# Score bias in an eight-core attention layer: two narrow matmuls in different rows of the array in place of two full ones

## The chip, the cores and the metric

The kernel runs on the 8 cores of one Trainium2 chip. Cores 2b and 2b+1 share batch element b: each takes every second group of 128 tokens as its own queries and outputs, and computes keys and values for all 4096 tokens of its batch element. The cores don't exchange anything. The metric is the device time of the slowest core in microseconds (us). Three runs of the kernel before took 4225.99, 3879.38 and 3720.32 us (median 3879.38).

## The reference, cut to what matters

A decoder layer: normalise x, project it, run two attention branches with 8 heads of 128 each, gate and mix them, project, then a second gated step and a final normalisation. The parts that the change touches are the scores of both branches:

```python
# FoX: causal, with a forget gate that is added to the logits
c = lax.cumsum(logf, axis=2)
logits = jnp.einsum('bhqd,bhsd->bhqs', q_c, k).astype(jnp.float32) * scale
logits = logits + (c_c[..., None] - c[:, :, None, :])
logits = jnp.where(mask[None, None], logits, -jnp.inf)
w = jax.nn.softmax(logits, axis=-1)

# MoBA: each query sees its own block of 256 keys (causal)
# and the 3 past blocks with the largest q . mean(k_block)
_, top_idx = lax.top_k(gscore, n_sel)
mask = (kpos <= t_c[...]) & v_c[...]
logits = jnp.where(mask, logits, -jnp.inf)
```

The kernel computes scores transposed, with keys on the partitions and queries along the free dimension. What must be added to them is then, for FoX, one number per query (the query's c; the key's c comes in as the bias of the exponential) and, for MoBA, one number per query and block of 256 keys (zero or a large negative number).

## The kernel before, in words

The work has an x stage (normalise and transpose 4096 tokens, project the first head), a loop over 16 heads (0 to 7 FoX, 8 to 15 MoBA), and a last part that mixes, projects and normalises. In the profile below the head loop's attention lies between 270 and 3000 us.

**A head.** The tensor engine projects K, Q and V of the head and then runs `attention(a)` (L739): 40 steps, one for each pair of a tile t of 512 queries and a block i of 256 keys (i from 0 to 4t+3). A block has two halves w = 0, 1 of 128 keys. Step n of the loop issues `scores(a, n+1)`, then five matmuls of 512 columns from a filler (`fill_groups`, L699: the projections of the gates), then `values(a, n)` (L735). The scalar engine computes the exponential of a score pair (`probabilities`, L1057, L1059 for FoX and L1062 for MoBA), the vector and gpsimd engines sum the results for the softmax denominator, and `values` multiplies them with V. At the end of a tile the vector engine closes it (L1323, L1328) before the next tile's values may start. Score pairs go in turn to two psum tensors of two banks each, `psS0` and `psS1`; half w lies in bank w.

**The scores.** For each half `scores` issues a matmul of K with Q (L716), a matmul that adds the row (L720), and, in the last four blocks of a tile, one that adds a triangle (L723). In those four blocks only the columns from c0 = 128(i - 4t) on are computed, so their widths are 512, 384, 256 and 128 columns. The row is added by multiplying `biasM`, 128 partitions of which rows 0 to 15 hold the MoBA choice of this head and rows 32 to 39 the FoX sums of the 8 heads, with one column of the identity matrix, repeated 128 times. That is a matmul with 128 rows of contraction of which one counts. MoBA's tile 0 has no such row, since all its past blocks are chosen. Only the last instruction of `scores` signals the scalar engine.

**Who writes biasM.** Gpsimd clears it once (L899). In the x stage the vector engine's `cumulate` (L1187) writes the FoX rows for one quarter of the queries at a time (L1211, four times). For each MoBA head the scalar engine's `choice` (L1028) copies the choice out of psum, in two halves (L1032), while the tensor engine does the last part of the V projection (`project_v`, L616); `scores` waits for the second half's signal.

**The order of the work** is written out by hand in five programs, one for each engine, with semaphores between them. The sync and gpsimd engines' queues issue the transfers; nothing of them is at the lines that are changed. Other matmuls with fewer than 128 rows or columns exist in the x stage (`forget`, L624: 8 columns of weights; `turn_forget`, L634: 8 rows) and in MoBA's `turn_choice` (L686: 16 columns of weights). L596 is the transposition of x in the x stage, for which the vector engine's L1178 makes the normalised tokens.

Of the kernel before, what the change touches and what calls it, by code (L numbers as in the profile page):

```python
# [9 lines left out]
BF16 = mybir.dt.bfloat16  # L10
I32 = mybir.dt.int32
AF = mybir.ActivationFunctionType
ALU = mybir.AluOpType
# [8 lines left out]
NEG = -30000.0  # L22
# [6 lines left out]
ROOT_HD = math.sqrt(HD)  # L29
# [16 lines left out]
def is_fox(a):  # L46
    return a < NH
# [18 lines left out]
def ring_order():  # L66


    table, frees = {}, []
    count = {"act": 0, "dve": 0, "fill": 0}  # L70

    def use(key, engine):
        table[key] = len(frees)
        count[engine] += 1
        frees.append((engine, count[engine]))

    for u in range(10):
        if u >= 3 and u % 2 == 1:
            use(("fT", (u - 3) // 2), "dve")
        if 1 <= u <= 8:  # L80
            use(("f", u - 1), "act")
            use(("K", 0, u - 1), "act")
            use(("V", 0, u - 1), "act")
    for a in range(NA):
        qk = "act" if is_fox(a) else "dve"
        if a > 0:
            for u in range(8):
                use(("K", a, u), qk)
                if u == 1:
                    use(("den", a - 1, 3), "dve")  # L90
        for t in range(4):
            use(("Q", a, t), qk)
        if a > 0:
            for u in range(8):
                use(("V", a, u), "act")
                if not is_fox(a) and u == 3:
                    use(("gs", a), "dve")
                if not is_fox(a) and u == 6:
                    use(("selT", a, 0), "act")
                    use(("selT", a, 1), "act")  # L100
        for f in range(12):
            if f in DEN_BEFORE:
                use(("den", a, DEN_BEFORE[f]), "dve")
            if FILLS[f][0] == "Z":
                table[("F", a, f)] = len(frees)
                frees.append(("fill", 12 * a + f + 1))
            else:
                use(("F", a, f), "act")
    use(("den", NA - 1, 3), "dve")
    return table, frees  # L110


def build_program():
# [41 lines left out]
    def sb(name, shape, dt):  # L155
        return es.enter_context(nc.sbuf_tensor(name, list(shape), dt))
# [7 lines left out]
    identb = sb("identb", [128, 128], BF16)  # L164
# [11 lines left out]
    def carve(nwords):  # L176
        a = top[0]
        assert a + nwords <= AR_W, (a, nwords)
        top[0] = a + nwords
        return arena[:, a:a + nwords]  # L180

    def bfv(ap):
        return ap.bitcast(BF16)
# [3 lines left out]
    R = [es.enter_context(nc.psum_tensor("psR%d" % i, [128, 512], F32)) for i in range(3)]  # L187
# [30 lines left out]
    biasM = bfv(carve(1024))  # L218
    negc = carve(256).rearrange("p (w i h) -> p w i h", w=2, h=8)
    l0 = top[0]  # L220
    lf = [carve(512)[0:8, :] for _ in range(2)]
# [46 lines left out]
    RING, FREED_BY = ring_order()  # L268
# [96 lines left out]
    def at(key):  # L365

        return RING[key] + 1
# [17 lines left out]
    def half_tile(u):  # L385

        return u % 2, u // 2
# [176 lines left out]
    def tensor_program(e):  # L564
# [140 lines left out]
        def scores(a, n):  # L705
            N = 40 * a + n
            t, i = STEPS[n]
            c0 = max(0, i - 4 * t) * 128
            diag = i >= 4 * t
            masked = is_fox(a) or t > 0  # L710
            pS = S[N % 2]
            if N >= 2:
                e.wait_ge(a_P, N - 1)
            for w in range(2):
                q0 = t * 512
                ins = e.matmul(pS[:, w, c0:512], lhsT=K[:, i, w, :], rhs=Q[:, q0 + c0:q0 + 512],  # L716
                               start=True, stop=not masked)
                if masked:
                    row = 32 + a if is_fox(a) else i
                    ins = e.matmul(pS[:, w, c0:512], lhsT=identb[:, row:row + 1].broadcast_to([128, 128]),  # L720
                                   rhs=biasM[:, q0 + c0:q0 + 512], start=False, stop=True)
                if diag:
                    ins = e.matmul(pS[:, w, c0:c0 + 128], lhsT=identb[:], rhs=tri[:, w, :], start=False, stop=True,  # L723
                                   skip_group_check=True)
            ins.then_inc(pe_S, 1)
# [13 lines left out]
        def attention(a):  # L739
            fill = fill_groups(a)  # L740
            scores(a, 0)
            for n in range(40):
                if n + 1 < 40:
                    scores(a, n + 1)
                for _ in range(PER_STEP):
                    next(fill, None)
                if n == 0:

                    e.wait_ge(a_bank, freed(("V", a, 7)))
                values(a, n)  # L750
# [31 lines left out]
        for n in range(16):  # L782
            e.wait_ge(d_wab[n % 3], 16 * (n // 3 + 1))
            for tt in range(4):
                for which in (1, 0):
# [14 lines left out]
                    for c in range(8):  # L800
                        ch = 8 * which + c
                        if n == 0 and tt == 0 and ch != chunk_of(NA - 1):
                            e.wait_ge(d_gtl[ch], 16)
                        ins = e.matmul(FIRST[u % 7], lhsT=wabr[n % 3][:, ch, :],  # L804
                                       rhs=GTr[:, ch, tt * 512:(tt + 1) * 512], start=(c == 0), stop=(c == 7))
# [146 lines left out]
    def scalar_program(e):  # L952
# [75 lines left out]
        def choice(a, half):  # L1028

            key = ("selT", a, half)  # L1030
            e.wait_ge(pe_bank, at(key))
            e.activation(out=biasM[0:16, 512 + half * 768:512 + (half + 1) * 768],  # L1032
                         in_=R[RING[key] % 3][:].bitcast(BF16)[0:16, 0:768], func=AF.Copy, scale=NEG * ROOT_HD).then_inc(a_bank, 1)

        def tanh(a, f):
# [29 lines left out]
        for a in range(NA):  # L1065
            if is_fox(a):
                if a > 0:
                    for u in range(8):
                        empty_k(a, u)
                for t in range(4):  # L1070
                    empty(("Q", a, t), Q[:, t * 512:(t + 1) * 512])
            if a > 0:
                for u in range(8):
                    empty_v(a, u)
                    if not is_fox(a) and u == 6:
                        choice(a, 0)
                        choice(a, 1)
            if 1 <= a <= 4:
                tables(a)
            if a == 0:  # L1080
                e.wait_ge(v_bank, freed(("fT", 3)))
            for n in range(40):
                probabilities(a, n)
                for f in range(12):
                    if FILL_END[f] == n - 1:
                        tanh(a, f)

        for n in range(16):
            e.wait_ge(p_mix, 4 * (n + 1))
            e.dma_start(out=MT_s[:, :, n, :].rearrange("t p k -> p t k"),  # L1090
                        in_=mix[n % 2].rearrange("p (t k) -> p t k", k=128)).then_inc(d_mts[n % 2], 16)
# [37 lines left out]
        for t in range(16):  # L1129
# [8 lines left out]
            if t == 0:  # L1138
# [3 lines left out]
                         func=AF.Copy).then_inc(a_h2T, 1)  # L1142
# [18 lines left out]
    def vector_program(e):  # L1161
        steps = [0]

        def step(ins):

            ins.then_inc(v_step, 1)
            steps[0] += 1
            e.wait_ge(v_step, steps[0])
# [18 lines left out]
        def cumulate(tt):  # L1187


            lc = [lf[w].rearrange("p (c k) -> p c k", k=128) for w in range(2)]  # L1190
            e.wait_ge(a_lf, 2 * (tt + 1))
            for w in range(2):
                for k in range(4):
                    ins = e.tensor_tensor_scan(out=lc[w][:, k, :], data0=rst[:, 0:128], data1=lc[w][:, k, :], initial=0.0,
                                               op0=ALU.mult, op1=ALU.add)
            step(ins)
            tot = [lc[w][:, :, 127] for w in range(2)]
            step(e.tensor_tensor(out=s4, in0=tot[0], in1=tot[1], op=ALU.add))
            step(e.tensor_tensor_scan(out=inc4[tt % 2], data0=rst[:, 0:4], data1=s4,
                                      initial=(0.0 if tt == 0 else inc4[(tt - 1) % 2][:, 3:4]), op0=ALU.mult, op1=ALU.add))  # L1200
            step(e.tensor_tensor(out=exc4, in0=inc4[tt % 2], in1=s4, op=ALU.subtract))
            for w in range(2):
                step(e.scalar_tensor_tensor(out=off4[w], in0=tot[1 - w], scalar=rst[:, 128 + w:129 + w], in1=exc4,
                                            op0=ALU.mult, op1=ALU.add))
            for w in range(2):
                e.tensor_tensor(out=lc[w], in0=lc[w], in1=off4[w].unsqueeze(2).broadcast_to([8, 4, 128]),
                                op=ALU.add).then_inc(v_c, 1)
            e.wait_ge(v_c, 2 * (tt + 1))
            if tt == 0:
                e.wait_ge(p_setup, 1)  # L1210
            e.tensor_scalar(out=biasM[32:40, tt * 512:(tt + 1) * 512], in0=lf[1], scalar1=-ROOT_HD, scalar2=None,  # L1211
                            op0=ALU.mult).then_inc(v_chat, 1)

# [7 lines left out]
        for g in range(32):  # L1221
# [6 lines left out]
            if u >= 3 and u % 2 == 1 and g % 4 == 1:  # L1228
                keep_forget((u - 3) // 2)
        empty_x(31)  # L1230
        cumulate(3)
        keep_forget(3)

# [129 lines left out]
        for a in range(NA):  # L1363
            if a > 0:
                close(a - 1, 3)
            if not is_fox(a):
                m = a - NH
                for u in range(8):
                    w, tt = half_tile(u)
# [202 lines left out]
```

## Time and profile before

| | |
|---|---|
| profiled execution, time | 3723.6 us |
| its span on the slowest core (core 7) | 3722.0 us |
| spans of the 8 cores | 3700.0 to 3722.0 us |
| tensor engine, matmuls busy | 3420.4 us (92%) |
| tensor engine, weight loads busy | 1873.3 us (50%) |
| vector / scalar / gpsimd busy | 1659.5 / 1232.2 / 1082.8 us |
| mean granted clock of the tensor engine | 0.967 (core 7) |
| L716, 1280 matmuls / L720, 1216 matmuls, busy | 438.7 / 424.0 us |

The profile is of one execution. Matmuls overlap one another in the pipeline, so their busy times add up to more than the time they take; the distance from one start to the next is what a matmul costs in a train. PE is the tensor engine's matmul, PEld its weight load, DVE the vector engine, ACT the scalar engine, POOL gpsimd.

### The profile page before, as it was taken

The page shows a single profiled execution, that of the slowest core. Times are in us where ns is not written, and L with a number is a line of the kernel's source. Part 1 is how long each engine was busy: PE and PEld are TensorE (multiplying, and loading weights), DVE is VectorE, ACT ScalarE, POOL GpSimd, SP SyncE. Part 2 cuts the span into 40 slices and gives each one's busy share as a digit, 9 for nine tenths or more (in the row PEclk, how much of TensorE's full clock was granted, in tenths as well). Part 3 has the DMA queues.
Part 4 walks back from the last instruction along what each step waited for, and adds up shares of the span by engine and source line. Part 5 has one row for each costly group of instructions (what it writes and reads, how often), then busy time and mean ns, then how long its engine had stood idle before and what let it go on. Part 6 is the DMA issues. An engine that isn't in the chain of part 4 may idle for free.

```text
span 3722.0 us, 64234 instructions; the slowest of 8 cores (3700.0 to 3722.0 us)
## 1 busy us (share of the span) xinstructions
PE 3420.4 (92%) x23104; PEld 1873.3 (50%) x23104; DVE 1659.5 (45%) x2192; ACT 1232.2 (33%) x1980; POOL 1082.8 (29%) x940
## 2 busy tenths in 40 slices
PE   4679779696969999999999999999999999999998
PEld 3444536353544664646465564646465544444443
DVE  4435151423333425165646555565646544333333
ACT  5545142423333425242232414132231400133333
POOL 0005041323223325142332415142332533222222
PEclk8789989898989999999999999999999999999999
DMA  6422311222222112223323232322323466612221
GB/s 188 147 77 49 54 34 31 43 41 43 43 42 39 35 38 48 45 60 82 93 48 107 56 86 63 93 74 68 101 52 94 135 205 197 220 63 97 91 93 74
DMA packets 122662, 302.38 MB, mean 81 GB/s; under 512 B 43464, under 2 KB 69968, under 8 KB 111184
## 3 DMA queue, kind: packets, MB, share of 16 engines
q1 hardware_dynamic: 67216, 196.45, 15.8%
q0 software_dynamic: 19808, 76.65, 12.5%
q10 hardware_dynamic: 35328, 25.17, 2.1%
q8 instruction: 192, 3.15, 0.3%
q14 instruction: 118, 0.97, 0.1%
HBM read 320.87 MB, written 80.22 MB: 108 GB/s over the span
## 4 chain that ended last, share of the span: by engine, by line
PE 82%; DVE 6%; ACT 4%; DMA 4%; issue 3%; POOL 0%; DVEq 0%; ACTq 0%; SPq 0%; POOLq 0%
PE psR L699 15%; PE psR L605 13%; PE psR L616 12%; PE psO L735 6%; PE psS L716 6%; PE psS L720 6%; PE psS L814 6%; PE psS L804 3%; PE psO L856 3%; PE psR L856 3%; DMA arena<-pos_all 2%; PE psR L804 2%; PE psR L667 1%; PE psR L624 1%; DMA arena<-CS_s 1%
## 5 line engine op out<-in xcount | busy, mean ns | idle before, releaser
L929 POOL TENSOR_TENSOR arena<-arena 128x512 f32<-128x512 f32 (+3 forms) x576 | 762.9, 1324 | 450.6 <-ACT arena L1059 231.5
L699 PE MATMUL psR<-hT,arena 128*128 128x512 bf16 x3072 | 775.4, 381 | 0.0
L605 PE MATMUL psR<-hT,arena 128*128 128x512 bf16 x3072 | 675.6, 381 | 16.2 <-DVE arena L1266 15.9
L1315 DVE TENSOR_TENSOR arena<-arena 128x512 f32<-128x512 f32 (+3 forms) x576 | 399.6, 694 | 500.2 <-ACT arena L1059 254.9
L605 PEld LDWEIGHTS psR<-hT,arena 128*128 128x128 bf16 x3072 | 299.7, 98 | 385.7 <-issue 35.9
L735 PE MATMUL psO<-arena 128*128 128x512 bf16 (+3 forms) x1280 | 342.5, 349 | 160.9 <-ACT arena L1059 134.8
L616 PE MATMUL psR<-arena,hT 128*128 128x128 bf16 x8192 | 474.5, 221 | 1.1 <-DVE arena L1266 0.5
L616 PEld LDWEIGHTS psR<-arena,hT 128*128 128x128 bf16 x8192 | 470.1, 99 | 6.3 <-issue 2.4
L699 PEld LDWEIGHTS psR<-hT,arena 128*128 128x128 bf16 x3072 | 292.1, 98 | 335.2 <-issue 32.1
L716 PE MATMUL psS<-arena 128*128 128x512 bf16 (+3 forms) x1280 | 438.7, 348 | 1.1 <-ACT arena L985 1.1
L720 PE MATMUL psS<-arena,identb 128*128 128x512 bf16 (+1 forms) x1216 | 424.0, 351 | 0.0
L1062 ACT ACTIVATE arena<-psS 128x1024 bf16<-128x1024 f32 (+1 forms) x320 | 285.9, 896 | 388.5 <-PE psS L720 228.8
L886 POOL DMA_DIRECT2D arena<-w_main x96 | 52.3, 546 | 1091.2 <-PE psR L605 658.5
L996 ACT ACTIVATE arena<-psR 128x512 bf16<-128x512 f32 x128 | 76.5, 598 | 758.5 <-PE psR L616 758.5
L1057 ACT ACTIVATE arena<-psS,arena 128x512 bf16<-128x512 f32 (+1 forms) x320 | 199.5, 623 | 339.7 <-PE psS L720 107.1
L735 PEld LDWEIGHTS psO<-arena 128*128 128x128 bf16 x1280 | 120.4, 98 | 326.6 <-issue 195.2
L1334 DVE RECIPROCAL arena<-psR 128x512 f32<-128x512 f32 x64 | 214.5, 3351 | 43.1 <-PE psR L667 43.1
L1312 DVE CAST arena<-arena 128x512 f32<-128x512 bf16 x64 | 27.5, 429 | 441.4 <-ACT arena L1059 273.0
L948 POOL TENSOR_TENSOR arena<-arena 128x512 f32<-128x512 f32 x64 | 110.0, 1727 | 391.9 <-DVE arena L1476 391.9
L814 PE MATMUL psS<-hT,arena 128*128 128x512 bf16 x960 | 212.1, 379 | 0.3 <-DVE arena L1413 0.3
L1059 ACT ACTIVATE arena<-psS,arena 128x512 bf16<-128x512 f32 (+1 forms) x320 | 197.3, 617 | 0.0
L716 PEld LDWEIGHTS psS<-arena 128*128 128x128 bf16 x1280 | 125.8, 98 | 120.0 <-issue 3.2
(129 smaller groups left out, 3189.2 us busy)
## 6 DMA issues: line engine op xcount, KB each, us to landing
arena<-x_all SPq DMA_DIRECT2D x48, 1024.0 KB, 5.0
arena<-w_main POOLq DMA_DIRECT2D x96, 512.0 KB, 6.1
arena<-CS_s SPq DMA_DIRECT2D x96, 512.0 KB, 4.0
SG_s<-arena SPq DMA_DIRECT2D x128, 128.0 KB, 1.9
arena<-SG_s SPq DMA_DIRECT2D x16, 1024.0 KB, 8.1
out<-arena ACTq DMA_DIRECT2D x16, 1024.0 KB, 3.9
WO_s<-w_o POOLq DMA_DIRECT2D x16, 512.0 KB, 12.1
PG_s<-w_pg POOLq DMA_DIRECT2D x16, 512.0 KB, 14.0
```

Source lines behind the costliest of these rows:

```text
L605: ins = e.matmul(pk[:], lhsT=wb[:, c, :], rhs=hT[w][:, c, tt * 512:(tt + 1) * 512], start=(c == 0), stop=(c == NCH - 1))
L616: ins = e.matmul(pk[:, t4 * 128:(t4 + 1) * 128], lhsT=hT[w][:, c, i * 128:(i + 1) * 128], rhs=wb[:, c, :], start=(c == 0 and t4 == 0), sto ...
L699: ins = e.matmul(pk[:], lhsT=wb[:, c, :], rhs=hT[1][:, c, tt * 512:(tt + 1) * 512], start=(c == 0), stop=(c == NCH - 1))
L716: ins = e.matmul(pS[:, w, c0:512], lhsT=K[:, i, w, :], rhs=Q[:, q0 + c0:q0 + 512], start=True, stop=not masked)
L720: ins = e.matmul(pS[:, w, c0:512], lhsT=identb[:, row:row + 1].broadcast_to([128, 128]), rhs=biasM[:, q0 + c0:q0 + 512], start=False, stop ...
L735: ins = e.matmul(O[:, c0:512], lhsT=V[:, i, w, :], rhs=PT[N % 3][:, w, c0:512], start=(i == 0 and w == 0), stop=(i == 4 * t + 3 and w == 1 ...
L814: ins = e.matmul(BANKS[b], lhsT=mxt[t % 2][:, c, :], rhs=WOr[:, c, b * 512:(b + 1) * 512], start=(c == 0), stop=(c == NCH - 1))
L856: ins = e.matmul(BANKS[4 + 2 * (b % 2)], lhsT=h2T[:, c, :], rhs=PGr[:, c, b * 512:(b + 1) * 512], start=(c == 0), stop=(c == NCH - 1))
L929: e.tensor_tensor(out=accP[:, c0:512], in0=accP[:, c0:512], in1=PT[N % 3][:, 0, c0:512], op=ALU.add).then_inc(p_acc, 1)
L1062: e.activation(out=PT[N % 3][:, :, c0:512], in_=S[N % 2][:, :, c0:512], func=AF.Exp, scale=QSCALE).then_inc(a_P, 1)
L1315: e.tensor_tensor(out=acc[:, c0:512], in0=acc[:, c0:512], in1=PT[N % 3][:, 1, c0:512], op=ALU.add).then_inc(v_acc, 1)
L1334: e.reciprocal(out=accD[tile % 2], in_=R[RING[key] % 3][:]).then_inc(v_bank, 1)
```

## The change

The row is kept at two places of `biasM`. FoX's rows are written to partitions 0 to 7 as well as 32 to 39, MoBA's to partitions 32 to 47 as well as 0 to 15. For half w, the bias matmul uses only the 8 or 16 partitions from 32w on, of both `biasM` and the identity. The loops are split so that both score matmuls come first, then both bias matmuls, then both triangles.

```diff
--- before.py
+++ after.py
@@ -711,15 +711,20 @@
             pS = S[N % 2]
             if N >= 2:
                 e.wait_ge(a_P, N - 1)
+            q0 = t * 512
             for w in range(2):
-                q0 = t * 512
                 ins = e.matmul(pS[:, w, c0:512], lhsT=K[:, i, w, :], rhs=Q[:, q0 + c0:q0 + 512],
                                start=True, stop=not masked)
-                if masked:
-                    row = 32 + a if is_fox(a) else i
-                    ins = e.matmul(pS[:, w, c0:512], lhsT=identb[:, row:row + 1].broadcast_to([128, 128]),
-                                   rhs=biasM[:, q0 + c0:q0 + 512], start=False, stop=True)
-                if diag:
+            if masked:
+
+                nrow, row = (8, a) if is_fox(a) else (16, i)
+                for w in range(2):
+                    r0 = 32 * w
+                    ins = e.matmul(pS[:, w, c0:512],
+                                   lhsT=identb[r0:r0 + nrow, r0 + row:r0 + row + 1].broadcast_to([nrow, 128]),
+                                   rhs=biasM[r0:r0 + nrow, q0 + c0:q0 + 512], start=False, stop=True)
+            if diag:
+                for w in range(2):
                     ins = e.matmul(pS[:, w, c0:c0 + 128], lhsT=identb[:], rhs=tri[:, w, :], start=False, stop=True,
                                    skip_group_check=True)
             ins.then_inc(pe_S, 1)
@@ -1030,6 +1035,8 @@
             key = ("selT", a, half)
             e.wait_ge(pe_bank, at(key))
             e.activation(out=biasM[0:16, 512 + half * 768:512 + (half + 1) * 768],
+                         in_=R[RING[key] % 3][:].bitcast(BF16)[0:16, 0:768], func=AF.Copy, scale=NEG * ROOT_HD)
+            e.activation(out=biasM[32:48, 512 + half * 768:512 + (half + 1) * 768],
                          in_=R[RING[key] % 3][:].bitcast(BF16)[0:16, 0:768], func=AF.Copy, scale=NEG * ROOT_HD).then_inc(a_bank, 1)
 
         def tanh(a, f):
@@ -1208,6 +1215,7 @@
             e.wait_ge(v_c, 2 * (tt + 1))
             if tt == 0:
                 e.wait_ge(p_setup, 1)
+            e.tensor_scalar(out=biasM[0:8, tt * 512:(tt + 1) * 512], in0=lf[1], scalar1=-ROOT_HD, scalar2=None, op0=ALU.mult)
             e.tensor_scalar(out=biasM[32:40, tt * 512:(tt + 1) * 512], in0=lf[1], scalar1=-ROOT_HD, scalar2=None,
                             op0=ALU.mult).then_inc(v_chat, 1)
 
```

## Rows read from the trace of the kernel before

**Rows 1.** The page's busy times: us (share of the span) x instructions.
```profile
PE 3420.4 (92%) x23104; PEld 1873.3 (50%) x23104; DVE 1659.5 (45%) x2192; ACT 1232.2 (33%) x1980; POOL 1082.8 (29%) x940
```
**Rows 2.** The page's chain of waits that ended last, by engine and line.
```profile
PE 82%; DVE 6%; ACT 4%; DMA 4%; issue 3%; POOL 0%; DVEq 0%; ACTq 0%; SPq 0%; POOLq 0%
PE psR L699 15%; PE psR L605 13%; PE psR L616 12%; PE psO L735 6%; PE psS L716 6%; PE psS L720 6%; PE psS L814 6%; PE psS L804 3%; PE psO L856 3%; PE psR L856 3%; DMA arena<-pos_all 2%; PE psR L804 2%; PE psR L667 1%; PE psR L624 1%; DMA arena<-CS_s 1%
```
**Rows 3.** Waits of TensorE: line, whom for, us in total, times, longest.
```profile
PE psO L735 <- ACT arena L1059: 134.8, 26, 36.8
PE psS L596 <- DVE arena L1178: 98.3, 21, 21.8
```
**Rows 4.** Busy by stretch: us, each engine's busy (x), clock, DMA share, GB/s.
```profile
270.00:3000.00 2730.00, 2550.76 (x18322) 1432.79 (x18321) 1279.36 (x1695) 901.16 (x1399) 889.30 (x800) 0.97 0.27 63
```
**Rows 5.** Timeline, two steps of head 3: start us, us, engine line op.
```profile
903.42 0.38 PE L716 MATMUL psS<-arena 128*128 128x512 bf16 x1
903.63 0.38 PE L720 MATMUL psS<-arena,identb 128*128 128x512 bf16 x1
903.85 0.38 PE L716 MATMUL psS<-arena 128*128 128x512 bf16 x1
904.07 0.38 PE L720 MATMUL psS<-arena,identb 128*128 128x512 bf16 x1
904.28 1.24 PE L699 MATMUL psR<-hT,arena 128*128 128x512 bf16 x5
905.97 0.59 PE L735 MATMUL psO<-arena 128*128 128x512 bf16 x2 [0.45 <-ACT arena L1059]
```
**Rows 6.** TensorE's groups by form: L720's matmuls, xcount, busy us, mean ns.
```profile
L720 PE MATMUL psS<-arena,identb 128*128 128x512 bf16 x880 | 333.7, 379 | 0.0
...
L720 PE MATMUL psS<-arena,identb 128*128 128x384 bf16 x112 | 36.5, 326 | 0.0
...
L720 PE MATMUL psS<-arena,identb 128*128 128x256 bf16 x112 | 31.7, 283 | 0.0
...
L720 PE MATMUL psS<-arena,identb 128*128 128x128 bf16 x112 | 22.1, 222 | 0.0
```
**Rows 7.** Timeline, a train of V projection matmuls of 128 columns.
```profile
1724.81 1.89 PE L616 MATMUL psR<-arena,hT 128*128 128x128 bf16 x31
```
**Rows 8.** The page's group of weight loads of L605: xcount, busy us, mean ns.
```profile
L605 PEld LDWEIGHTS psR<-hT,arena 128*128 128x128 bf16 x3072 | 299.7, 98 | 385.7 <-issue 35.9
```
**Rows 9.** Timeline at four places where the form of the matmul changes.
```profile
46.60 0.38 PE L624 MATMUL psR<-hT,wfb 128*8 128x512 bf16 x1
46.91 0.17 PEld L596 LDWEIGHTS psS<-identb,arena 128*128 128x128 bf16 x3 [0.43 <-issue]
...
161.12 0.31 PE L596 MATMUL psS<-identb,arena 128*128 128x128 bf16 x1
161.36 0.28 PEld L634 LDWEIGHTS psR<-ident,arena 8*128 8x128 f32 x2 [0.20 <-issue]
...
258.46 0.20 PE L634 MATMUL psR<-ident,arena 8*128 8x8 f32 x1
258.59 0.11 PEld L605 LDWEIGHTS psR<-hT,arena 128*128 128x128 bf16 x2
258.60 0.60 PE L605 MATMUL psR<-hT,arena 128*128 128x512 bf16 x2
...
1726.48 0.22 PE L616 MATMUL psR<-arena,hT 128*128 128x128 bf16 x1
1726.63 0.28 PE L686 MATMUL psR<-identb,arena 128*16 128x128 bf16 x2
```
**Rows 10.** The two lines that gain a copy, and TensorE's wait beside one.
```profile
L1211 DVE TENSOR_SCALAR arena<-arena x4: 416/416/418, 91.8 to 258.0; 8x512 bf16<-8x512 f32 x4
...
L1032 ACT ACTIVATE arena<-psR x16: 783/783/783, 1727.3 to 2891.4; 16x768 bf16<-16x768 bf16 x16
...
156.44 1.49 PE L596 MATMUL psS<-identb,arena 128*128 128x128 bf16 x16 [3.22 <-DVE arena L1178]
```

## The prediction

> **What bounds the kernel now.** I read the page's busy times first: TensorE is busy for 92% of the span and VectorE, the next engine, for 45% [rows 1]. The chain of work that ended last agrees: 82% of it is TensorE, and the two lines that the change touches, L716 and L720, hold 6% each [rows 2]. The list of TensorE's waits tells how much room there is. Its largest entry, 134.8 us before the value products L735, is 26 waits of which the longest is 36.8 us; the next, 98.3 us, lies in the transposition of x ahead of any attention [rows 3]. In the stretch that holds all attention, 270 to 3000 us, TensorE is busy for 2550.8 of 2730 us at a mean granted clock of 0.97 [rows 4]. So time that the score matmuls gain or lose is gained or lost by the kernel, unless it falls just ahead of one of those waits.
>
> Then one step of the attention loop. A full step issues score, bias, score, bias, 0.21 to 0.22 us from one start to the next (903.42, .63, .85, 904.07, 904.28); the five filler matmuls take 1.24 us from the first start to the last end with 0.38 for one, so (1.24-0.38)/4 = 0.215 each; the loads of the weights don't show between them [rows 5]. The next step shows the room: 0.45 us of waiting for ScalarE at 905.97 before the values of a new tile. What is measured is a train of 0.216 us for 512 columns; the durations of 379 ns overlap and aren't costs. For 128 columns the train is (1.89-0.22)/30 = 0.056 us [rows 7]; 384 and 256 columns lie between, at 0.163 and 0.110.
>
> **The change part by part.** (a) *What runs side by side.* The bias matmuls are 880 of 512 columns and 112 each of 384, 256 and 128 [rows 6], so 440 full pairs and 56 of each narrow width, 608 in all. Before, a pair takes two trains. After, the two members lie in different quarters of the array's rows and write different banks. If they overlap wholly, one train goes: 440 x 0.216 + 56 x (0.163 + 0.110 + 0.056) = 95.0 + 18.4 = 113.4 us.
>
> (b) *What a pair costs at its two ends.* Around a pair the array changes from 128 rows to 32 and back. The trace of before has such changes, in the stages where a matmul uses 8 rows or 8 or 16 columns [rows 9]. At 46.60 a matmul of 512 columns of the narrow form starts, and the next, of full form, starts at 46.91, with its load at 46.91 too: 0.31 where the train is 0.216, so 0.096 more. At 1726.48 the last full matmul of 128 columns starts, and the first of the other form at 1726.63: 0.149 where the train is 0.056, so 0.093 more. The change of rows itself, with 8 rows, shows at 161.12 (half clock) as 0.24 where that train is 0.107, with TensorE's load row naming 0.20 us of "issue" ahead of it, and at 258.46 to 258.60 on the way back as 0.136. All agree: the next load starts only after what runs has left the array, whichever dimension changes. In the way back at 258.60 the second matmul follows after 0.226 instead of 0.216, so I add 0.010 there for weights that weren't loaded ahead. A pair pays 0.096 + 0.096 + 0.010 = 0.202 us, and 608 of them 122.8 us. The bounds of one change are 0.073 (0.136 less the 0.063 at which those 8-row matmuls follow one another) and 0.136 (0.24 less 0.107, at half clock); most attention runs near full clock, so I take 0.096. The Trainium skill says the same as a rule, and against the change: in "TensorEngine Tiling (Array Packing)", Tiling Modes, going from one tiling mode to another, unlike going from tile to tile, drains the engine. By that rule the count of changes matters and not that of tiles, which is how the 608 x 2 above is counted; the trace agrees, with 0.31 for 0.216.
>
> (c) *How late the second member starts.* Nothing in the trace runs two matmuls side by side, so this is bounded. Below: after a change two loads lie within 0.11 us at 258.59 where one takes 0.098 [rows 8, 9], so the second starts some 0.01 after the first. Above: it starts when the first has streamed, a full train, and (a) is nothing. Between them lies 0.056, the closest at which any load and matmul here follow another [rows 7]. The second member's load goes to rows that the first doesn't use, and a full-array matmul already starts 0.01 after its own load (258.59, 258.60), so I take 0.02, near the row of the two loads; 608 x 0.02 = 12.2 us. The Trainium skill, "TensorE: Matmul & The Clock Gate", Part 3, gives about 4 ns between the starts of tiles in different row groups. By that figure this term would be 2.4 us and the sum some 10 us lower; no row here shows it.
>
> (d) *Order.* The two score matmuls now precede both biases and the two triangle matmuls follow. Nothing waits between: the only signal is on the last instruction, as before, and ScalarE reads both halves after it. Zero; keeping them apart would need more changes of mode, and they are grouped so that each step has two.
>
> (e) *Second copies.* VectorE gains four operations of 0.416 us in the x stage [rows 10]. TensorE waits there for VectorE's L1178 (3.22 us at 156.44), so three of the four may lie on the path, 1.2 us; the fourth, at 258.0, has TensorE's 15.7 us of projections beside it. Below it costs nothing, above 1.7. ScalarE gains 16 copies of 783 ns, two a head in the last eight heads [rows 10]. They run beside the last V projection, whose 64 matmuls of 128 columns take 64 x 0.056 = 3.6 us; all four copies take about 3.0. Zero; without that cover at most 16 x 0.78 = 12.5 us. No DMA is added or moved.
>
> (f) *What waits absorb.* Of the pairs, those directly ahead of the wait at the start of a tile (as at 905.97) are full ones, three a head, with a balance near zero by (a) to (c). Nothing is taken off.
>
> The sum: -113.4 + 122.8 + 12.2 + 1.2 = **+22.8 us**. A full pair comes to 0.202 + 0.02 - 0.216 = +0.006 us, a pair of 128 columns to 0.202 + 0.02 - 0.056 = +0.166: the full ones break even and the 168 narrow ones lose. The profiled execution took 3723.6 us (span 3722.0), so **3746 us**. Of the three runs shown 3720.3 is beside this one; the median, 3879.4, is 4.2% above the work that the trace shows, and I forecast against the profiled one.
>
> **The rivals.** *They don't overlap* (slower). If the second member's load, or the array's output, waits for the first, each pair keeps both trains and pays both changes: 608 x 0.202 = 122.8, with (e) 3723.6 + 124 = **3848 us**, 3.3% slower. Its place is the second bias matmul. It decides over 2% (74.5 us) from 0.105 us between the two starts: (74.5 - 9.4 - 1.2)/608. For it speaks that no row shows any overlap; against it, that loads already run under matmuls everywhere and that the banks differ. Chance 0.20; 0.02 more for changes at their upper bound with a lag of 0.056.
>
> *Changes to or from this form are cheap* (faster). If the 32-row form needn't drain, a pair saves a whole train: 3723.6 - 113.4 + 12.2 + 1.2 = **3624 us**, 2.7% faster. For over 2% some 0.080 of the 0.096 to 0.106 must go at both ends. Against it stand the 8-row rows at 161.12 and 258.46. Chance 0.07. If only one end is cheap, 608 x 0.1 = 61 less: 3685, within 2%; chance 0.06.
>
> *The change doesn't do what it says*: the two are issued as full-array matmuls with fewer rows. Then no mode changes and nothing overlaps: 3724 + 1 = **3725 us**. Against it: the 8-row loads of L634 behave as a form of their own. Chance 0.05.
>
> **How the numbers follow.** The forecast has 0.60; its own range, with a lag of 0.005 to 0.056 and the small terms, is 3725 to 3772. Of the within-2% cases there are also the 0.05 and the 0.06. For 8 in 10 the range must take in the serial case: 3700 to 3855. Under it lie the cheap changes. A measurement of this kernel tells about 2% from no change; faster by more 0.07, within 0.71, slower by more 0.22.
>
> **What would show it.** In a full step, from the last score matmul to the first filler: (b) right if the first bias starts 0.31 after the last score, and the filler 0.31 after the second bias, and wrong at 0.22; (c) by the distance of the two bias starts, 0.02 against 0.22; (a) and the sum by the step from values to values, which stays within 0.03 us in a full step and grows some 0.17 in the step of 128 columns. TensorE's waits for ScalarE should be as before. The forecast is wrong if either distance differs by over 0.1 us or if the granted clock in attention moves.

## The result and the profile after

The changed kernel takes 1.0039 times the time of the kernel before, with a 95% interval of 1.0021 to 1.0057: against the profiled execution of 3723.6 us that is 14.5 us more (7.8 to 21.2). Ratios here leave out the executions, some of every kernel's, that are several per cent longer at a lower granted clock on one die, which are also why the median of all six runs of before, 3747.0 us, is above that of after, 3738.7; the other five of after lie between 3736.7 and 3738.9 us. The forecast was 22.8 us more, or 0.61%: the right direction, under 2% as forecast, and a size just outside the interval. The time lies in the range of 3700 to 3855 us.

The page after, busy times and waits of TensorE (line, whom for, us in total, times, longest):

```profile
PE 3437.0 (92%) x23104; PEld 1770.5 (47%) x23104; DVE 1661.2 (44%) x2196; ACT 1246.3 (33%) x1996; POOL 1084.9 (29%) x940
...
PE psO L740 <- ACT arena L1066: 137.3, 28, 37.5
PE psS L596 <- DVE arena L1185: 99.1, 21, 22.5
```

Against [rows 1, 3] nothing seems to have happened: TensorE is busy for 92% before and after and waits for the same two causes, 137.3 for 134.8 and 99.1 for 98.3 us. A matmul's recorded 379 ns reach 163 beyond its train of 216, so TensorE counts as busy while it drains, and the change must be read from starts. Here are the score parts of two steps after: a full one of head 6, and the one of 128 columns of head 3 (timeline: start, us from the first start to the last end, engine, line). L716 is the score, L723 the bias, L728 the triangle, L699 the filler. They answer to [rows 5] and [rows 7]:

```profile
1440.06 0.59 PE L716 MATMUL psS<-arena 128*128 128x512 bf16 x2
1440.59 0.39 PE L723 MATMUL psS<-arena,identb 8*128 8x512 bf16 x2
1440.91 1.25 PE L699 MATMUL psR<-hT,arena 128*128 128x512 bf16 x5
...
907.54 0.28 PE L716 MATMUL psS<-arena 128*128 128x128 bf16 x2
907.74 0.23 PE L723 MATMUL psS<-arena,identb 8*128 8x128 bf16 x2
907.90 0.28 PE L728 MATMUL psS<-tri,identb 128*128 128x128 bf16 x2
```

Two L723 of 512 columns now end 0.39 us after the first began, where one alone takes 0.386: they run side by side. The second score matmul starts at 1440.06 + 0.216 = 1440.28, the biases at 1440.59, so the way in, from a full matmul to the narrow form, takes 0.31; the way out, to the filler, is 1440.91 - 1440.59 = 0.32. From the first score to the filler are 0.85 us, for 0.86 in [rows 5]: a draw. In the narrow step two scores and two biases take 907.90 - 907.54 = 0.36, where four trains of 0.056 are 0.22. In the trace's full resolution the two biases start 3 or 4 ns apart in all 608 pairs; in the full pairs the way in is 0.312 (median) and the way out 0.317.

Because the attention loop is so regular, its steps can be compared one by one. Take the distance from one `values` to the next, the median over the eight heads of a kind (FoX or MoBA) and the six cores whose records are complete, and of this after less before, in ns. The width is that of the scores issued in the step:

```
step (tile, block)          FoX    MoBA
full width                  -4.5   -4.5
384 / 256 / 128 columns     +49 / +102 / +155, both (MoBA's tile 0: 0, no pair)
first block of tiles 1-3   -100   -101
(2, 4), fp32 denominator    +87    +87
sum of all steps of a head +910   +600
```

The first step of the FoX heads, of 256 columns, has +152 here: in heads 1 to 4 it follows a long wait and scatters by up to 0.7 us in every kernel, and in heads 0 and 5 to 7 it is +102. Eight heads of each kind make 12.1 us. Of the 14.5 that is all but 2.4, and the interval is wider than that. The granted clock from 270 to 3000 us is 0.97 as before.

### The profile page after: what moved, and what is told of

It reads as the page before. It is cut to its first block, busy times and chain, and to the rows that moved or that the text cites. A ratio compares the mean times of both kernels' runs of the same rounds, so it can differ in the third digit from the quotient of the medians.

```text
span 3737.4 us, 64254 instructions; the slowest of 8 cores (3722.7 to 3737.4 us)
## 1 busy us (share of the span) xinstructions
PE 3437.0 (92%) x23104; PEld 1770.5 (47%) x23104; DVE 1661.2 (44%) x2196; ACT 1246.3 (33%) x1996; POOL 1084.9 (29%) x940
## 4 chain that ended last, share of the span: by engine, by line
PE 81%; DVE 7%; DMA 5%; ACT 4%; issue 3%; POOL 0%; DVEq 0%; ACTq 0%; SPq 0%; POOLq 0%
PE psR L699 17%; PE psR L616 12%; PE psR L605 11%; PE psO L740 6%; PE psS L716 6%; PE psS L819 5%; PE psS L723 5%; PE psS L809 3%; PE psO L861 3%; PE psR L861 3%; DMA arena<-pos_all 2%; PE psR L809 2%; PE psR L667 1%; PE psS L728 1%; DMA arena<-CS_s 1%
## 5 line engine op out<-in xcount | busy, mean ns | idle before, releaser
L699 PE MATMUL psR<-hT,arena 128*128 128x512 bf16 x3072 | 780.0, 383 | 0.0
L605 PE MATMUL psR<-hT,arena 128*128 128x512 bf16 x3072 | 675.5, 381 | 14.7 <-DVE arena L1274 14.5
L1323 DVE TENSOR_TENSOR arena<-arena 128x512 f32<-128x512 f32 (+3 forms) x576 | 391.5, 680 | 516.3 <-ACT arena L1066 265.7
L740 PE MATMUL psO<-arena 128*128 128x512 bf16 (+3 forms) x1280 | 342.5, 349 | 158.8 <-ACT arena L1066 137.3
L605 PEld LDWEIGHTS psR<-hT,arena 128*128 128x128 bf16 x3072 | 299.8, 98 | 384.1 <-issue 34.1
L699 PEld LDWEIGHTS psR<-hT,arena 128*128 128x128 bf16 x3072 | 261.7, 98 | 321.6 <-issue 115.8
L716 PE MATMUL psS<-arena 128*128 128x512 bf16 (+3 forms) x1280 | 340.6, 348 | 1.1 <-ACT arena L990 1.1
L1064 ACT ACTIVATE arena<-psS,arena 128x512 bf16<-128x512 f32 (+1 forms) x320 | 199.5, 623 | 346.4 <-PE psS L728 111.0
L740 PEld LDWEIGHTS psO<-arena 128*128 128x128 bf16 x1280 | 120.5, 98 | 324.8 <-issue 193.6
L1320 DVE CAST arena<-arena 128x512 f32<-128x512 bf16 x64 | 27.6, 431 | 435.6 <-ACT arena L1066 270.1
L723 PE MATMUL psS<-arena,identb 8*128 8x512 bf16 (+3 forms) x1216 | 219.0, 357 | 0.0
L1066 ACT ACTIVATE arena<-psS,arena 128x512 bf16<-128x512 f32 (+1 forms) x320 | 197.4, 617 | 0.0
L716 PEld LDWEIGHTS psS<-arena 128*128 128x128 bf16 x1280 | 122.3, 98 | 118.9 <-issue 4.9
```

The lines of the kernel that those rows point to most:

```text
L605: ins = e.matmul(pk[:], lhsT=wb[:, c, :], rhs=hT[w][:, c, tt * 512:(tt + 1) * 512], start=(c == 0), stop=(c == NCH - 1))
L699: ins = e.matmul(pk[:], lhsT=wb[:, c, :], rhs=hT[1][:, c, tt * 512:(tt + 1) * 512], start=(c == 0), stop=(c == NCH - 1))
L723: ins = e.matmul(pS[:, w, c0:512], lhsT=identb[r0:r0 + nrow, r0 + row:r0 + row + 1].broadcast_to([nrow, 128]), rhs=biasM[r0:r0 + nrow, q0 ...
L740: ins = e.matmul(O[:, c0:512], lhsT=V[:, i, w, :], rhs=PT[N % 3][:, w, c0:512], start=(i == 0 and w == 0), stop=(i == 4 * t + 3 and w == 1 ...
L1323: e.tensor_tensor(out=acc[:, c0:512], in0=acc[:, c0:512], in1=PT[N % 3][:, 1, c0:512], op=ALU.add).then_inc(v_acc, 1)
```

## The experiments

**Only the order.** `order_only` keeps the full matmuls and writes no copies:

```diff
             for w in range(2):
-                if masked:
-                    ins = e.matmul(pS[:, w, c0:512], lhsT=identb[:, row:row + 1].broadcast_to([128, 128]), ...)
+            if masked:
...
+                for w in range(2):
+                    ins = e.matmul(pS[:, w, c0:512], lhsT=identb[:, row:row + 1].broadcast_to([128, 128]), ...)
...
```

> The matmuls of before, all with 128 rows, no second copies, but in the new order: both score matmuls, both biases, both triangles. Theory A: nothing changes, ratio 1.000 within 0.1%, all steps as before, tile starts too. Rival B (the order costs or gives something): ratio 1.002 to 1.004, or the tile starts shorten by 0.10 us here as well.

No ratio was taken; the slowest core's span is 3724.2 us for 3722.0. The steps are as before to 2 ns, save the first of the FoX heads, the one that scatters, at 11, and sum to 0.1 us. The order alone is worth nothing that the steps show.

**No overlap.** `same_rows` puts both biases of a pair into the same rows:

```diff
-                    r0 = 32 * w
+                    r0 = 0
```

> The changed kernel with both bias matmuls of a pair in the same rows (0 to 7 or 0 to 15), so they can't lie side by side; the changes of form are the same. Theory A: the second starts a train after the first, 0.21 us at 512 columns, and 440 x 0.213 + 56 x (0.160 + 0.107 + 0.053) = 112 us come on top of the changed kernel's: about 3850 us, ratio to before 1.034. Rival (rows don't matter, any two matmuls with few rows lie side by side): starts 0.003 us apart, time as the changed kernel's, 3738 us.

The ratio is 1.0316 (1.0297 to 1.0336). A full step:

```profile
1480.38 0.59 PE L716 MATMUL psS<-arena 128*128 128x512 bf16 x2
1480.91 0.60 PE L723 MATMUL psS<-arena,identb 8*128 8x512 bf16 x2
1481.44 1.25 PE L699 MATMUL psR<-hT,arena 128*128 128x512 bf16 x5
```

The pair takes 0.60 us for 0.39: in full resolution the second bias starts 0.227 after the first, a train and 0.011 more. The filler starts 0.53 after the pair's start for 0.32. The steps with a pair are +208 ns against before, whatever their width, which is the bare price of going in and out; the exceptions are the first step of the FoX heads, the denominator's (+300) and the starts of tiles 1 to 3, where all of it lies under a wait (-106). The ratio is near the 3.3% at which the slower rival was priced, with 3.3% inside its interval: few rows alone don't give the overlap, separate rows do. The two biases write different psum banks in every kernel here, so whether that is needed as well isn't tested.

**Twice the changes.** `four_changes` issues score, bias, score, bias with the narrow biases:

```diff
-            for w in range(2):
-                ins = e.matmul(pS[:, w, c0:512], lhsT=K[:, i, w, :], ...)
...
                 for w in range(2):
                     r0 = 32 * w
+                    e.matmul(pS[:, w, c0:512], lhsT=K[:, i, w, :], ..., start=True, stop=False)
```

> The changed kernel with each score matmul directly ahead of its bias, so that the two biases are 8- or 16-row matmuls one by one: four changes of form a pair in place of two, and no overlap. Theory A: a change costs 0.096 us going in and 0.10 to 0.11 coming back, whatever the width, so every step with a row to add is 0.41 us longer than before, full or narrow, less 0.1 at the tile starts: 608 x 0.41 - 5 = 244 us, about 3965 us, ratio 1.066. Rival (a change is cheap and the narrow steps lost for another reason): well under 0.2 us a step.

No ratio was taken here either; the slowest core's span is 3954.2 us, 232 above before.

```profile
1523.19 0.38 PE L720 MATMUL psS<-arena 128*128 128x512 bf16 x1
1523.50 0.39 PE L721 MATMUL psS<-arena,identb 8*128 8x512 bf16 x1
1523.82 0.39 PE L720 MATMUL psS<-arena 128*128 128x512 bf16 x1
1524.14 0.38 PE L721 MATMUL psS<-arena,identb 8*128 8x512 bf16 x1
1524.46 1.25 PE L699 MATMUL psR<-hT,arena 128*128 128x512 bf16 x5
```

Each start is 0.31 to 0.32 after the last where a train is 0.216, and the steps with a row to add are +416 ns, full or of 128 columns: twice the 208. The price is one of the change of form alone. The exceptions are again the first FoX step, the denominator's (+507) and the tile starts: 32 of these 48 are at -107 and 16 at +48, where 0.1 us less than the full price was expected. That is why the time came out 12 us short of the 244 expected.

**More rows.** `rows64` gives each bias 64 rows:

```diff
-                nrow, row = (8, a) if is_fox(a) else (16, i)
+                nrow, row = (64, a) if is_fox(a) else (64, i)
...
-                    r0 = 32 * w
+                    r0 = 64 * w
```

> The changed kernel with 64 rows for each bias matmul (0 to 63 and 64 to 127; the second copies lie from partition 64 on). Theory A (any change of form empties the array, and any two separate groups of rows overlap): as the changed kernel, starts 0.003 us apart, steps -0.005, +0.049, +0.102, +0.155, ratio 1.004. Rival (the price of a change, or the overlap, depends on how many rows a matmul takes): another distance into or out of the pair than 0.31 and 0.32 us.

```profile
1439.66 0.59 PE L716 MATMUL psS<-arena 128*128 128x512 bf16 x2
1440.19 0.39 PE L723 MATMUL psS<-arena,identb 64*128 64x512 bf16 x2
1440.51 1.25 PE L699 MATMUL psR<-hT,arena 128*128 128x512 bf16 x5
```

The same 0.39 and 0.32; the biases again start 3 or 4 ns apart; steps of -3, +50, +104, +157 ns; ratio 1.0052 (1.0032 to 1.0072), step sum 13.0 us. Two halves of the array do as well as two quarters.

**Why the tile starts gain.** Nothing in the prediction made the first block of a tile 0.10 us shorter. There TensorE waits before `values` for a chain that starts with the exponential of that block: ScalarE, then VectorE's copy (L1320) and its closing of the old tile (L1331, L1336). In head 6, first before (ACT L1057 is the exponential, L735 the values), then after (L1064 and L740):

```profile
1426.71 0.69 ACT L1057 ACTIVATE arena<-psS,arena 128x512 bf16<-128x512 f32 x1 [1.53 <-PE psS L720]
1427.37 0.28 PE L735 MATMUL psO<-arena 128*128 128x128 bf16 x2
...
1430.03 0.38 PE L735 MATMUL psO<-arena 128*128 128x512 bf16 x1 [0.45 <-ACT arena L1059]
```

```profile
1436.31 0.69 ACT L1064 ACTIVATE arena<-psS,arena 128x512 bf16<-128x512 f32 x1 [1.43 <-PE psS L723]
1437.07 0.27 PE L740 MATMUL psO<-arena 128*128 128x128 bf16 x2
...
1437.75 0.43 DVE L1320 CAST arena<-arena 128x512 f32<-128x512 bf16 x1 [2.40 <-ACT arena L1066]
...
1438.09 0.68 DVE L1331 TENSOR_TENSOR arena<-arena 128x512 f32<-128x512 f32 x1
...
1438.69 0.69 DVE L1336 TENSOR_TENSOR arena<-psO,arena 128x512 f32<-128x512 f32 x1
...
1439.63 0.38 PE L740 MATMUL psO<-arena 128*128 128x512 bf16 x1 [0.35 <-ACT arena L1066]
```

From exponential to values are 3.32 us in both. The profile puts the wait down to L1066, but `values` waits there for the signal of L1336, which ends at 1439.38, and follows it by 0.25; in `same_rows` the exponential L1066 that it names ends 0.2 us after these values have started. The signal to ScalarE is given at the end of the pair, the change back comes behind it, and so the exponential starts 0.76 us ahead of the previous values, where it was 0.66. The wait is 0.35 for 0.45: the change back lies under it. To test that reading, `pair_first` moves the pair ahead of the scores, so that the way out lies ahead of the signal:

```diff
+            if masked:
+                for w in range(2):
+                    ins = e.matmul(pS[:, w, c0:512], lhsT=identb[r0:r0 + nrow, ...], ..., start=True, stop=False)
             for w in range(2):
-                ins = e.matmul(pS[:, w, c0:512], lhsT=K[:, i, w, :], ..., start=True, stop=not masked)
+                ins = e.matmul(pS[:, w, c0:512], lhsT=K[:, i, w, :], ..., start=not masked, stop=True)
```

> The changed kernel, but each pair of biases is issued ahead of its two score matmuls instead of behind them. As many changes of form, as much overlap. Theory A: the steps cost what they cost in the changed kernel, but ScalarE is told later, because the change back to full rows now lies ahead of the signal; so the three later tile starts of a head are no longer 0.10 us shorter than before, and the time is 48 x 0.10 = 5 us above the changed kernel: some 3743, ratio to before 1.005. Rival (the tile starts shorten for another reason): tile starts as in the changed kernel, ratio 1.004.

```profile
1432.20 0.69 ACT L1064 ACTIVATE arena<-psS,arena 128x512 bf16<-128x512 f32 x1 [1.53 <-PE psS L724]
...
1432.85 0.28 PE L740 MATMUL psO<-arena 128*128 128x128 bf16 x2
1433.06 0.39 PE L720 MATMUL psS<-arena,identb 8*128 8x512 bf16 x2
1433.38 0.60 PE L724 MATMUL psS<-arena 128*128 128x512 bf16 x2
...
1435.51 0.38 PE L740 MATMUL psO<-arena 128*128 128x512 bf16 x1 [0.45 <-ACT arena L1066]
```

The exponential is 0.65 ahead of the values, the wait is 0.45 again, and the tile starts are -1 ns against before in place of -100; all other pair steps but the denominator's are as in the changed kernel. The steps sum to 15.5 us, 3.4 above the changed kernel and not 5, because the +87 ns of the denominator went too (below). The ratio, 1.0038 (1.0024 to 1.0052), contains what either theory gives and can't tell 3.4 us; the trace does.

**Full widths only.** `wide_only` keeps the pair in separate rows where c0 = 0:

```diff
+            if c0 == 0:
                 ... the changed kernel's matmuls
+            else:
+                ... the matmuls of before
```

> The pair in separate rows is used only where its width is 512 columns (440 of 608); the 168 narrower ones are as in the kernel before. Theory A (the balance of a pair decides): per step the trace of the changed kernel shows -0.005 us for a full pair and +0.049, +0.102, +0.155 for 384, 256 and 128 columns, and -0.10 us at the three later tile starts of a head. Without the narrow ones 56 x 0.306 = 17 us go: some 3721 us, 0.3% under before to equal with it (ratio 0.998 to 1.001), and the steps of the narrow blocks are back to 2.27, 2.06, 1.74 us. Rival B (the time comes from the second copies or the new order, which are kept here): the ratio stays near 1.004.

Ratio 0.9988 (0.9977 to 1.0000); narrow steps 0, full -4.5, tile starts -101 ns, sum -4.9 us. The 17 us of the narrow blocks are what made the change a loss. The copies are still written here, so they are out as the main cause. The new order is kept at full width only, against what the expectation says; for it `order_only` speaks.

**The tile starts alone.** `starts_only` uses the pair for block 0 of each tile:

```diff
-            if c0 == 0:
+            if i == 0:
```

> The pair in separate rows only for the first block of a tile (64 blocks, 56 of them with a row to add), full matmuls in all other steps. Theory A: the change back to full rows lies behind ScalarE's signal and under the wait at the tile start, so the three later tile starts of a head stay 0.10 us shorter and every other step is as before: 48 x 0.10 = 4.8 us under before, ratio 0.9987. Rival (the tile starts gain from the pairs of the steps ahead, which leave ScalarE earlier): the tile starts go back to 0 and the ratio to 1.000.

The three later tile starts of a head are -102 ns with the other steps between +1 and -5, save the first of the FoX heads, which scatters (+82 here, 0.7 us of the sum). So it is the block's own pair that gains, as theory A has it. The sum is -4.5 us for the -4.8 expected. The ratio, 1.0003 (0.9985 to 1.0021), contains both 0.9987 and 1.000 and decides nothing.

**The denominator.** In one step of a head the fp32 matmul L667, which runs in two passes, stands directly behind a pair. The timeline after, its matmuls and then its weight loads:

```profile
1282.74 0.39 PE L723 MATMUL psS<-arena,identb 8*128 8x512 bf16 x2
1283.06 1.12 PE L667 MATMUL psR<-arena 128*128 128x512 f32 x2
...
1283.06 0.30 PEld L667 LDWEIGHTS psR<-arena 128*128 128x128 f32 x2 [0.23 <-issue]
```

In the same step before, and in the other places before and after, the two take 1.02 us:

```profile
1263.03 1.02 PE L667 MATMUL psR<-arena 128*128 128x512 f32 x2
```

Behind a pair the second starts 0.53 in place of 0.43 after the first. With bf16 weights behind a pair the second matmul is only 0.010 late. `wide_best` is `wide_only` with the full matmuls in that step:

```diff
-            if c0 == 0:
+            if c0 == 0 and n != 17:
```

> The pair in separate rows for full widths only, and not in step 17 of a head, where the fp32 denominator matmul follows it. Theory A, from the steps of the trace with full widths only: they sum to 4.9 us under before; the 16 steps with the denominator, +0.087 us each there, go back to 0, so 6.3 us under before: ratio 0.998, about 3717 us. Rival (the 0.087 us has nothing to do with the fp32 matmul behind the pair): that step stays at +0.087 or the next denominator's step takes it, and the ratio is 0.999.

The step is back at 0 and no other takes it; the sum is -6.6 us for the -6.3 expected. The ratio, 0.9990 (0.9980 to 1.0000), is the rival's 0.999 and doesn't exclude 0.998: here too the step decides and not the time. That the fp32 matmul behind the pair makes the +87 ns is shown by this and by `pair_first`; that its weight load is what comes late is read from the load's row. Both full-width versions are thus 5 to 7 us below before by their steps, which is at the edge of what the runs resolve, and clearly below the changed kernel.

## Why the prediction was right and where it missed

**What bounds the kernel** held: 12.1 us of TensorE's steps came out as 14.5 (7.8 to 21.2) in the time.

**(a) Side by side** held, 113.4 us of matmul time taken away. `same_rows` adds 98.4 us of steps to the changed kernel's. Another 48 x 0.213 = 10.2 are absorbed at its tile starts, and the two pairs ahead of a FoX head's first values, not counted in steps, are 8 x (0.213 + 0.160) = 3.0. Together that is 111.6, and 113.4 less the lag of 2.1 below is 111.3.

**(b) The two ends** held nearly: 0.096 + 0.096 + 0.010 was the forecast, 0.096 + 0.102 + 0.010 = 0.208 the measurement, so 126.5 us for 122.8. Reading the price from changes of another kind and width [rows 9] came out well: the way in is 0.095 or 0.096 more than the train at all four widths, and only the way back to full rows is 0.006 dearer than the 0.096 of the column form at 46.60. The rule of the Trainium skill ("TensorEngine Tiling (Array Packing)", Tiling Modes) agrees in both halves: each change of form here has its price, and the two tiles of a pair, 3 or 4 ns apart, have none between them.

**(c) The lag** is the step that failed. The forecast took 0.020 us, between 0.01 and 0.216; it is 0.0035 in every pair, below the lower bound that I gave. That makes 2.1 us for 12.2, ten too many, and is the largest error of the sum. The bound was read from two full-array loads at 258.59, some 0.01 apart; the two loads for separate rows start 3 or 4 ns apart. With the figure of the Trainium skill ("TensorE: Matmul & The Clock Gate", Part 3), about 4 ns, the trace of the changed kernel agrees. The low end of the range that I gave the forecast case, 3725, doesn't follow from the terms named there either: a lag of 0.005 and no cost of the copies give 3736.

**(f) What waits absorb** missed too, and with it the forecast that the waits stay as before. I took only the pairs' balance into account, which is near zero, and not where the signal lies in it: the way out is behind the signal and under the wait, which is one for VectorE's closing and not for ScalarE as I read it. 48 tile starts at 0.096 beyond the full step's balance give back 4.6 us; `pair_first` and `starts_only` show the cause. **Missing altogether** was the fp32 load behind a pair: 16 x 0.092 = 1.5 us.

**(d)** held by `order_only`. **(e)** can be followed only locally. After, VectorE's next large operation starts 2.53 us after L1213 where it was 2.11 after L1206 (the second of its three places; 0.42 or 0.43 later in each), so 1.3 us may be on the path as said; the last transposition L596 ends between 242 and 247 us, depending on the core, in every kernel, so the effect on the time stays open. ScalarE's four copies end at 1740.96, 0.6 us before the head's first score at 1741.55:

```profile
1737.73 0.78 ACT L1037 ACTIVATE arena<-psR 16x768 bf16<-16x768 bf16 x1
...
1737.98 3.73 PE L616 MATMUL psR<-arena,hT 128*128 128x128 bf16 x64
1738.53 0.80 ACT L1039 ACTIVATE arena<-psR 16x768 bf16<-16x768 bf16 x1
1739.35 0.80 ACT L1037 ACTIVATE arena<-psR 16x768 bf16<-16x768 bf16 x1
1740.16 0.80 ACT L1039 ACTIVATE arena<-psR 16x768 bf16<-16x768 bf16 x1
...
1741.55 0.59 PE L716 MATMUL psS<-arena 128*128 128x512 bf16 x2
```

The sum with the measured terms: -113.4 + 126.5 + 2.1 - 4.6 + 1.5 + 1.3 = 13.4 us, for 22.8 forecast and 14.5 (7.8 to 21.2) measured. Of the rivals, *they don't overlap* was excluded by the starts 3 ns apart and by `same_rows`; *cheap changes* by the way in and out and by `four_changes`; *the change doesn't do what it says* by the same two, a way in of 0.31 and biases that start together. The forecast that a full pair breaks even and the narrow ones lose is what happened (-0.005 for +0.006; +0.155 for +0.166).

## What to carry to other kernels

Putting two matmuls with few rows side by side saves one train of the wider columns but costs a fixed 0.21 us for going to that form and back, so a single pair between full matmuls only breaks even at 512 columns and loses at 384 and below. By the same sum it would pay where several such matmuls stand together, an estimate that no run here tests. When a step has such a fixed tail, put it behind the signal that others wait for, and keep fp32 weights from coming next. Differences of a few us in 3700 are read from the distances between like starts, not from busy times or totals.

## What the runs showed of the hardware that I had not expected

- At the full clock the price of a change of form hardly depends on width (512 to 128 columns), on whether rows or columns change, or on 8, 16 or 64 rows: 0.093 to 0.096 us beyond the train going in, 0.096 (the column form at 46.60) to 0.103 (64 rows) coming back, plus 0.010 for the second matmul. At half the clock the way in at 161.12 in [rows 9] cost 0.135.
- Two bf16 loads and matmuls for separate rows start 3 to 4 ns apart; two in the same rows start 0.227 us apart at 512 columns, a train and 0.011, even though they are only 8 or 16 rows high.
- Directly behind a change of form the second pass of an fp32 matmul is 0.104 us late, ten times what a second bf16 matmul is.
